# One layer of attention, retention and expert retrieval: a packed scatter, gates applied earlier, wider splits with four buffers and x1 stored in row order

## The chip, the cores and the metric

The kernel runs on one core of one Trainium2 chip. The core has TensorE (PE), VectorE (DVE), ScalarE (ACT), GpSimd (POOL) and SyncE (SP), which work through their own instruction streams and wait for one another on semaphores, a shared SBUF of 128 partitions, a PSUM of eight banks, and 16 DMA engines. The metric is the device time of one execution in microseconds (us); less is better.

## What is computed

One post-norm layer on 256 tokens of width 2048, everything float32. Token mixing comes first, then a retrieval of single-neuron experts (PEER), which is what the change is about:

```python
def peer_ffn(x, w_pq, sub_keys, expert_u, expert_v):
    q = (xt @ w_pq).reshape(n_tok, PEER_HEADS, 2, PEER_HALF)
    scores = jnp.einsum('thcd,hckd->thck', q, sub_keys)
    s_top, i_top = lax.top_k(scores, PEER_TOPK)            # 16 of 128, twice a head
    ...
    best, pos = lax.top_k(cand, PEER_TOPK)                 # 16 of the 256 pairs
    expert_idx = jnp.take_along_axis(cand_idx, pos, axis=-1)
    gate = jax.nn.softmax(best, axis=-1)
    def block(args):                                       # 128 tokens
        u = jnp.take(expert_u, idx_b, axis=0)
        act = jax.nn.gelu(jnp.einsum('thkd,td->thk', u, xb), approximate=False)
        v = jnp.take(expert_v, idx_b, axis=0)
        return jnp.einsum('thk,thkd->td', (g_b * act), v)

def reference(x, ...):
    mix = token_mixer(x, ...)
    x = layer_norm(DEEPNORM_ALPHA * x + mix, ln1_w, ln1_b)
    ffn = peer_ffn(x, ...)
    return layer_norm(DEEPNORM_ALPHA * x + ffn, ln2_w, ln2_b)
```

There are 8 heads with 16 experts each, so 128 experts a token, out of 16384; expert_u and expert_v are 134 MB each.

## The kernel before

All large products run in float32r with each operand split in a high and a low part (high times high, high times low, low times high). For weights, SyncE loads 512 KB pieces into one of four `raw` slots, ScalarE rounds them into `split_hi`, VectorE or GpSimd subtracts into `split_lo`, TensorE multiplies and hands the buffer back by `split_free`. `split_hi` and `split_lo` have four slots of 512 columns.

The stages, in order: the input projection, attention and retention, the output projection and the first norm, which writes `x1_cols`, the queries with w_pq, then the score stage (to 1273 us), the value stage, and the second norm.

*The experts are not gathered but computed densely.* The score stage goes through all 128 tiles of 128 experts, in 64 pairs: U is loaded, transposed by VectorE (`turn_u`), split, and multiplied with all 256 tokens; `add_halves` adds the two halves of a tile's result, `gelu` makes activations, and they stay in SBUF in `wexp` (expert on the partition, token along the row). The tokens are in an inner order so that the last 64 of each row's 256 are the upper half of the second block of tokens; these 64 (`HB`, "own" tokens) are treated apart. For the other 192 (`DENSE`) a dense matrix of gates is built in DRAM: GpSimd scatters one gate for each token and chosen expert into `gate_dram`, which SyncE cleared before, by indirect DMAs with an addition (`scatter`, L1958), one DMA for each of the 128 places of a token in each of the two blocks FULL (128 tokens) and PART (its first 64). Then GpSimd loads the gates of a pair of tiles (`load_gates`, L1982, three slots) and multiplies them onto `wexp` (`apply_gates`, L1990).

The value stage goes through the same tiles: for tiles 0 to 123 (`value_tile`) V is loaded in halves of 1024 columns (`v_half`, L366), split by quarters of 512, and multiplied with the split gates-times-activations (`wsplit`), five matmuls of 128x512 a quarter (three for FULL, two for PART), which accumulate in all eight PSUM banks. The last four tiles are held in buffers of their own (`end_hi`, `end_lo`, `wend`) and finished bank by bank.

The own 64 tokens are done by gathering: their activations go to DRAM (`store_act`, L421, in SyncE's queue, four pairs late), GpSimd gathers them again by the chosen experts, four columns at a time (`load_acts`, L2006), weighs them with their gates (`weigh`, L2014), and gathers the chosen rows of V (`load_row`, L1999, 128 rows of 8 KB, two for each token, three slots); VectorE adds each to `row_sum` in two halves of 1024 columns (L1751). There are 64 such steps. At the start of the value stage `row_sum` gets x1 of these tokens, times alpha.

x1 is stored to DRAM in one DMA in the column order in which it is computed (`x1_dram`, L412), in which 32-element runs are interleaved. It comes back in natural order by DMAs with 128-byte pieces: eight for `row_sum` (L441) and sixteen for `x1_back` (L463).

Order is set by hand: each engine's stream is the order of the code, and each DMA waits in the queue of the engine that issues it. In SyncE's queue the loads of V stand behind the last four pairs' `store_act` and the eight loads into `row_sum`:

```python
for pair in range(PAIRS - STORE_LAG, PAIRS):
    store_act(pair)
sp.wait_ge(split_free, Q_V + SPLITS)
...                                                        # 8 DMAs into row_sum
v_pairs(1, END_LOADS)
```

## Time and profile before

| | us |
|---|---|
| median of 3 runs | 1972.63 (1971.11 to 1980.1) |
| the profiled execution | 1977.53 |
| its span | 1975.7 |
| TensorE busy | 1887.2 (96%) |
| VectorE busy | 1600.8 (81%) |
| ScalarE busy | 1031.9 (52%) |
| GpSimd busy | 1002.3 (51%) |
| moved by DMA | 480.54 MB, mean 243 GB/s |

A share of busy time is a mean over stages with different limits; windows of the trace give the shares stage by stage. Matmuls overlap in the trace: one of 128x512 is shown with 0.39 us but the next starts sooner, so the pace is read from start times. A window's count takes in matmuls that reach over its edge.

### The profile page before, as it was taken

What the parts mean: (1) busy time and instruction counts of PE and PEld (TensorE: products, weight loads), DVE (VectorE), ACT (ScalarE), POOL (GpSimd) and SP (SyncE); (2) the same over time, 40 slices, a digit from 0 to 9 for tenths busy, and PEclk for the clock granted to TensorE, in tenths of its full rate; (3) what the DMA queues carried; (4) which work ended last, traced back from release to release, by engine and by line L of the source; (5) the groups of instructions that cost most, each with busy time, mean ns of one, the idle gap of its engine ahead of it and who ended that gap; (6) DMA issues with size and microseconds to landing.
All of it is one profiled execution on the core that took longest, in us unless ns stands there. A gap on an engine that the chain in (4) does not pass through costs nothing.

```text
span 1975.7 us, 36205 instructions
## 1 busy us (share of the span) xinstructions
PE 1887.2 (96%) x9326; PEld 1574.4 (80%) x9326; DVE 1600.8 (81%) x2538; ACT 1031.9 (52%) x2098; POOL 1002.3 (51%) x770
## 2 busy tenths in 40 slices
PE   9999999999999999999999999979989998888995
PEld 7888888887888888888888888867767777666784
DVE  4555776766889889999999999769889988876886
ACT  4455555544655554444454454445555555444563
POOL 0000330200889998888888887544644644442213
PEclk9999999999999999999999999989999999998997
DMA  7788775676587787999999999989999999999984
GB/s 252 234 278 277 233 234 159 198 221 177 172 203 192 188 205 178 195 193 194 195 193 195 194 194 201 264 260 352 335 326 334 350 339 342 345 280 285 326 299 137
DMA packets 321029, 480.54 MB, mean 243 GB/s; under 512 B 92880, under 2 KB 224112, under 8 KB 312080
## 3 DMA queue, kind: packets, MB, share of 16 engines
q1 hardware_dynamic: 276816, 400.01, 67.7%
q0 software_dynamic: 44160, 79.95, 15.2%
q8 instruction: 18, 0.29, 0.1%
q14 instruction: 35, 0.29, 0.1%
HBM read 453.41 MB, written 25.26 MB: 242 GB/s over the span
## 4 chain that ended last, share of the span: by engine, by line
PE 66%; issue 12%; POOL 11%; DMA 4%; DVE 4%; SPq 2%; ACT 1%; POOLq 0%; ACTq 0%; DVEq 0%
PE ps L754 24%; PE ps L760 12%; PE ps L507 9%; PE ps L509 9%; PE ps L508 9%; POOL rows L1999 3%; DMA raw<-in_expert_v 3%; POOL wexp L1990 3%; POOL picked_act L2006 3%; POOL gates L1982 2%; DVE split_lo L1227 1%; SPq L463 1%; PE ps L795 1%; PE ps L794 1%; SPq L441 1%
## 5 line engine op out<-in xcount | busy, mean ns | idle before, releaser
L1227 DVE TENSOR_TENSOR split_lo<-raw,split_hi 128x512 fp32r<-128x512 f32 x800 | 585.0, 755 | 269.0 <-ACT split_hi L851 267.3
L851 ACT ACTIVATE split_hi<-raw 128x512 fp32r<-128x512 f32 x840 | 518.3, 629 | 533.7 <-PE ps L509 218.9
L754 PE MATMUL ps<-act_both,split_hi 128*128 128x512 f32 x2048 | 513.2, 392 | 0.0
L754 PEld LDWEIGHTS ps<-act_both,split_hi 128*128 128x128 f32 x2048 | 368.6, 189 | 65.6
L1958 POOL DMA_INDIRECT gate_dram<-pick_n,places x256 | 380.4, 1486 | 78.1 <-issue 77.8
L1062 ACT ACTIVATE split_hi<-ps 128x512 fp32r<-128x512 f32 x368 | 209.3, 595 | 260.9 <-PE ps L760 259.4
L760 PEld LDWEIGHTS ps<-act_both,split_lo 128*128 128x128 f32 x2048 | 279.5, 190 | 19.9
L760 PE MATMUL ps<-act_both,split_lo 128*128 128x256 f32 x2048 | 285.8, 282 | 0.0
L507 PE MATMUL ps<-split_hi,act_both 128*128 128x512 f32 x688 | 274.7, 399 | 2.0 <-DVE act_both L1240 1.5
L509 PE MATMUL ps<-split_hi,act_both 128*128 128x512 f32 x688 | 268.7, 391 | 0.0
L508 PE MATMUL ps<-split_lo,act_both 128*128 128x512 f32 x688 | 268.0, 390 | 0.0
L507 PE MATMUL ps<-split_hi,wsplit 128*128 128x512 f32 x496 | 206.2, 416 | 62.1 <-DVE split_lo L1227 60.4
L1493 DVE TENSOR_TENSOR split_lo<-ps,split_hi 128x512 fp32r<-128x512 f32 x368 | 242.7, 679 | 15.1 <-ACT split_hi L1062 10.4
L1999 POOL DMA_INDIRECT rows<-in_expert_v,picked x64 | 92.2, 1441 | 296.7 <-DVE row_sum L1751 291.5
L1507 DVE STREAM_TRANSPOSE ps<-raw 128x1024 f32<-128x1024 f32 x184 | 231.6, 1259 | 7.8 <-DMA raw<-in_expert_u 1.3
L508 PE MATMUL ps<-split_lo,wsplit 128*128 128x512 f32 x496 | 196.8, 397 | 0.0
L509 PE MATMUL ps<-split_hi,wsplit 128*128 128x512 f32 x496 | 196.4, 396 | 0.0
L794 PE MATMUL ps<-split_hi,wsplit 128*128 128x512 f32 x496 | 196.0, 395 | 0.0
L795 PE MATMUL ps<-split_lo,wsplit 128*128 128x512 f32 x496 | 195.5, 394 | 0.0
L1938 POOL TENSOR_TENSOR split_lo<-u_cols,split_hi 128x512 fp32r<-128x512 f32 x144 | 184.8, 1310 | 19.6 <-ACT split_hi L1062 18.9
L507 PEld LDWEIGHTS ps<-split_hi,wsplit 128*128 128x128 f32 x496 | 94.6, 191 | 113.0 <-DVE split_lo L1227 95.9
L1751 DVE SCALAR_TENSOR_TENSOR row_sum<-rows,picked_w,row_sum 128x1024 f32<-128x1024 f32 x128 | 166.2, 1298 | 9.2 <-issue 8.7
(210 smaller groups left out, 2216.1 us busy)
## 6 DMA issues: line engine op xcount, KB each, us to landing
raw<-in_expert_u SPq DMA_DIRECT2D x1024, 128.0 KB
raw<-in_expert_v SPq DMA_DIRECT2D x256, 512.0 KB
raw<-in_w_in SPq DMA_DIRECT2D x112, 512.0 KB
gate_dram<-zeros SPq DMA_DIRECT2D x32, 512.0 KB, 6.1
raw<-in_w_out SPq DMA_DIRECT2D x32, 512.0 KB
raw<-in_w_pq SPq DMA_DIRECT2D x128, 128.0 KB
gates<-gate_dram POOLq DMA_DIRECT2D x64, 192.0 KB, 7.0
act_dram<-wexp SPq DMA_DIRECT2D x64, 64.0 KB
```

The costliest lines, as they stand in the source:

```text
L507: nc.tensor.matmul(acc, l_hi, r_hi, start=first, stop=False)
L508: nc.tensor.matmul(acc, l_hi, r_lo, start=False, stop=False)
L509: return nc.tensor.matmul(acc, l_lo, r_hi, start=False, stop=last)
L754: return nc.tensor.matmul(ps[:, bank, :], split_hi[:, q % SPLITS, i * P:(i + 1) * P], act_both[:, k, :, :].rearrange("p a t -> p (a t)"), ...
L760: return nc.tensor.matmul(ps[:, bank, 0:SEQ], split_lo[:, q % SPLITS, i * P:(i + 1) * P], act_hi[:, k, :], start=False, stop=False)
L794: nc.tensor.matmul(acc, both, r_hi, start=first, stop=False)
L795: return nc.tensor.matmul(acc, both, r_lo, start=False, stop=last)
L851: nc.scalar.activation(split_hi[:, q % SPLITS, :], raw[:, q // 2, q % 2, :], ACT.Copy).then_inc(hi_ready, 1)
L1227: vec.tensor_tensor(split_lo[:, q % SPLITS, :], raw[:, q // 2, q % 2, :], split_hi[:, q % SPLITS, :].bitcast(f32), ALU.subtract).then_inc( ...
L1493: vec.tensor_tensor(split_lo[:, q % SPLITS, :], ps[:, 4 + q % 4, :], split_hi[:, q % SPLITS, :].bitcast(f32), ALU.subtract).then_inc(lo_re ...
L1507: vec.transpose(dst.rearrange("p a (c g i) -> p g (a c) i", g=4, i=32), raw[:, k, :, :].rearrange("p a (b c q) -> p (a b) c q", b=2, c=8)) ...
L1958: eng.indirect_dma_start(gate_dram, bass.IndirectOffsetOnAxis(ap=places[0:own, b, k:k + 1], axis=0), pick_n[0:own, 2, b, k:k + 1], None, c ...
```

## The change

It has six parts.

1. *Scatter.* For the PART block the gates of heads' places 8 to 15 are moved to the free partitions 64 to 127 (`PACKED`), so a head needs eight scatters of 128 partitions instead of sixteen of 64. The gate matrix in DRAM has rows of 192 instead of 256, and 24 clearing DMAs instead of 32.
2. *Gates.* `APPLIED_AHEAD` is 48 pairs instead of 16, ahead of the row gathers in GpSimd's stream.
3. *Own activations.* `add_halves` writes to `halves`, not `wexp`; ScalarE makes `gelu` in two pieces and issues the store of the own 64 columns itself, one for each tile. `wexp` is 192 wide.
4. *Splits of V.* ScalarE and VectorE split units of 1024 columns in `v_hi`, `v_lo`, four slots each, and two tiles' weights at a time; `wsplit` has four slots. The loads wait for `v_lo_ready`.
5. *Rows.* Four slots for the gathered rows, each added in one instruction of 2048 columns. `row_sum` begins with the first product, without x1; the scaling and the two clearings on GpSimd are gone, and x1 of the own tokens comes into `x1_back` with the rest.
6. *x1.* It is stored in row order by sixteen DMAs and comes back by three.

```diff
-ZEROS = 32
+ZEROS = 24
+PACKED = TOPK // 2
-ROW_SLOTS = 3
+ROW_SLOTS = 4
+UNIT, UNITS = 2 * COLS, 4
-APPLIED_AHEAD = 16
-STORE_LAG = 4
+APPLIED_AHEAD = 48
...
-            sp.dma_start(x1_dram, x1_cols[:, :, :]).then_inc(x1_out, 16)
+            for b in range(TB):
+                for h in range(2):
+                    for r in range(ROWS):
+                        piece = x1_cols[:, b, h * 1024:h * 1024 + 1024]
+                        sp.dma_start(x1_rows[:, b, h, r, :, :], strided(piece)[:, r, :, :]).then_inc(x1_out, 16)
...
-                v_half(k // 2, k % 2, k)
-            for pair in range(PAIRS - STORE_LAG, PAIRS):
-                store_act(pair)
-
-            sp.wait_ge(split_free, Q_V + SPLITS)
-            sp.wait_ge(x1_out, 16)
-            for h in range(2):
-                cols = slice(h * 1024, h * 1024 + 1024)
-                natural = row_sum[0:HB, cols].rearrange("p (r c q) -> p r c q", r=ROWS, c=8)
-                for r in range(ROWS):
-                    sp.dma_start(natural[:, r, :, :], strided(x1_dram[HB:P, PART, cols])[:, r, :, :]).then_inc(own_in, 16)
+                v_unit(k // 2, k % 2, k)
...
-                        sp.wait_ge(lo_ready, i * 8 + (Q_V + 2 * n + 2 - 2 * RAWS))
-                        v_half(i * 2 + n // 2, n % 2, n)
+                        sp.wait_ge(v_lo_ready, i * 4 + (n + 1 - RAWS))
+                        v_unit(i * 2 + n // 2, n % 2, n)
...
-            for b in range(TB):
-                to_rows, of_rows = (slice(HB, P), slice(0, HB)) if b == PART else (slice(0, P), slice(0, P))
-                for h in range(2):
-                    v_pairs(END_LOADS + 3 + 2 * (2 * b + h), END_LOADS + 5 + 2 * (2 * b + h))
...
-                    for r in range(ROWS):
-                        sp.dma_start(natural[:, r, :, :], strided(x1_dram[of_rows, b, cols])[:, r, :, :]
-                                     ).then_inc(x1_in, 16)
-            v_pairs(END_LOADS + 3 + 4 * TB, HELD_AT // 2)
+            v_pairs(END_LOADS + 3, END_LOADS + 6)
+            sp.wait_ge(x1_out, X1_OUT)
+            sp.dma_start(x1_back[:, FULL, :], x1_dram[:, FULL, :]).then_inc(x1_in, 16)
+            v_pairs(END_LOADS + 6, END_LOADS + 9)
+            sp.dma_start(x1_back[HB:P, PART, :], x1_dram[0:HB, PART, :]).then_inc(x1_in, 16)
+            sp.dma_start(x1_back[0:HB, PART, :], x1_dram[HB:P, PART, :]).then_inc(x1_in, 16)
+            v_pairs(END_LOADS + 9, HELD_AT // 2)
...
+            def store_act(pair, t, bank):
+
+                n = pair * 2 + t
+                act.wait_ge(own_gelu, n + 1)
+                act.wait_ge(gelu_done, n + 1)
+                nc.scalar.dma_start(act_tiles[:, bass.ds(n, 1), :].rearrange("p a t -> p (a t)"),
+                                    halves[:, bank, DENSE:SEQ]).then_inc(act_out[bank], 16)
...
+            def split_w(pair):
+
+                slot, j = pair % 2 * 2, 2 * pair
+                act.wait_ge(applied, pair + 1)
+                if pair == 1:
+                    for bank in range(4):
+                        act.wait_ge(act_out[bank], 16 + 8 * PAIRS)
...
+            def split_v(unit):
+
+                slot = unit % UNITS
+                act.wait_ge(v_raw[slot], unit // RAWS * 16 + 16)
+                if unit >= UNITS:
+                    act.wait_ge(v_free, unit - UNITS + 1)
+                nc.scalar.activation(v_hi[:, slot, :], raw[:, slot, :, :].rearrange("p a b -> p (a b)"), ACT.Copy
+                                     ).then_inc(v_hi_ready, 1)
...
+                    if (n == 1 or n == 3 and pair % 12 == 8) and pair > FIRST_STEP and done < STEPS:
+                        add_row(done)
+                        done += 1
...
+                    per_head = (TOPK, PACKED)
+
                     def scatter(h, b):
 
-                        own = HB if b == PART else P
-                        for k in range(h * TOPK, (h + 1) * TOPK):
+                        for k in range(h * TOPK, h * TOPK + per_head[b]):
...
-                    pool.wait_ge(split_free, Q_V + SPLITS)
-                    for j in range(ROW_SLOTS):
+                    pool.wait_ge(v_free, 1)
+                    for j in range(2):
                         load_row(j)
-                    eng.memset(row_sum[HB:P, :], 0.0).then_inc(own_ready, 1)
-                    pool.wait_ge(own_ready, 1)
-                    pool.wait_ge(own_in, 16 * 2 * ROWS)
-                    eng.tensor_scalar(row_sum[0:HB, :], row_sum[0:HB, :], ALPHA, None, ALU.mult).then_inc(own_ready, 1)
-                    pool.wait_ge(act_out, 16 * PAIRS)
-                    load_acts(0)
+                    for bank in range(4):
+                        pool.wait_ge(act_out[bank], 16 + 8 * PAIRS)
+                    for k in range(2):
+                        load_acts(k)
+                    for j in range(2, ROW_SLOTS):
+                        load_row(j)
                     weigh(0)
```

SyncE's stream where x1 is stored, before (`x4` at a row's end is four such instructions, ISA and REGISTER_ALU are waits and counting):

```order
L337 DMA raw<-in_w_out 128x2x512 x14
L349 DMA raw<-in_w_pq 32x2x512 x32
L412 DMA x_dram<-x_cols 128x4096
L413 UNCONDITIONAL_BRANCH
L413 ISA
L349 ISA
L349 DMA raw<-in_w_pq 32x2x512
```

and now:

```order
L349 DMA raw<-in_w_out 128x2x512 x14
L361 DMA raw<-in_w_pq 32x2x512 x32
L428 DMA x_dram<-x_cols 128x8x32 x16
L429 UNCONDITIONAL_BRANCH
L429 ISA
L361 ISA
L361 DMA raw<-in_w_pq 32x2x512
```

The loads of the next group of w_pq stand behind sixteen DMAs where they stood behind one.

SyncE's stream from the last loads of U to the loop over V, before (L366 loads V, L421 stores activations):

```order
L426 COMPARE_AND_BRANCH
L366 DMA raw<-in_expert_v 128x1024 x4
L421 DMA act_dram<-wexp 128x2x64 x4
L441 DMA row_sum<-x_dram 64x8x32 x8
L444 UNCONDITIONAL_BRANCH
L444 ISA
L366 ISA
L366 DMA raw<-in_expert_v 128x1024
```

and now:

```order
L434 COMPARE_AND_BRANCH
L378 DMA raw<-in_expert_v 128x1024 x4
L441 UNCONDITIONAL_BRANCH
L441 ISA
L378 ISA
L378 DMA raw<-in_expert_v 128x1024
```

Nothing stands any more between the first four loads of V and the loop.

VectorE's stream in the value stage, before, for two tiles with two half rows:

```order
L1738 TENSOR_TENSOR wsplit<-wexp,wsplit 128x192
L1227 TENSOR_TENSOR split_lo<-raw,split_hi 128x512 x2
L1751 SCALAR_TENSOR_TENSOR row_sum<-rows_107,picked_w,row_sum 128x1024
L1227 TENSOR_TENSOR split_lo<-raw,split_hi 128x512 x2
L1738 TENSOR_TENSOR wsplit<-wexp,wsplit 128x192
L1227 TENSOR_TENSOR split_lo<-raw,split_hi 128x512 x2
L1751 SCALAR_TENSOR_TENSOR row_sum<-rows_107,picked_w,row_sum 128x1024
L1227 TENSOR_TENSOR split_lo<-raw,split_hi 128x512 x2
```

and now, for three tiles with the first product and the next row:

```order
L1759 TENSOR_TENSOR wsplit<-wexp,wsplit 128x2x192
L1766 TENSOR_TENSOR v_lo<-raw,v_hi 128x1024 x2
L1775 TENSOR_SCALAR row_sum<-rows_109,picked_w 128x2048
L1766 TENSOR_TENSOR v_lo<-raw,v_hi 128x1024 x2
L1759 TENSOR_TENSOR wsplit<-wexp,wsplit 128x2x192
L1766 TENSOR_TENSOR v_lo<-raw,v_hi 128x1024 x2
L1778 SCALAR_TENSOR_TENSOR row_sum<-rows_110,picked_w,row_sum 128x2048
```

Two tiles took twelve instructions of which the longest had 1024 columns; now they take six, and one of them has 2048.

## Rows read from the trace of the kernel before

**Rows 1.** window: busy us of PE, PEld, DVE, ACT, POOL; clock, DMA share, GB/s

```profile
1000.00:1100.00 100.00, 100.00 (x574) 88.02 (x574) 95.70 (x127) 48.95 (x108) 82.92 (x57) 1.00 0.93 194
```

**Rows 2.** waits, 800 to 1200 us: engine and line <- releaser: us, times, longest

```profile
ACT split_hi L1062 <- PE ps L760: 201.3, 142, 1.5
```

**Rows 3.** the same windows over four stretches of the value stage

```profile
1273.60:1300.00 26.40, 13.91 (x53) 11.00 (x52) 8.94 (x15) 8.10 (x20) 13.26 (x8) 0.74 0.82 261
1300.00:1740.00 440.00, 408.88 (x1717) 317.49 (x1716) 386.04 (x519) 243.31 (x516) 221.76 (x198) 1.00 0.93 333
1740.00:1840.00 100.00, 82.59 (x318) 64.20 (x316) 69.43 (x98) 44.69 (x94) 24.64 (x22) 0.90 0.89 279
1840.00:1932.00 92.00, 90.96 (x398) 74.03 (x397) 78.99 (x123) 57.65 (x127) 17.64 (x14) 1.00 0.88 316
```

**Rows 4.** PE in order of time: start us, us, engine line op [idle before]

```profile
1273.57 0.40 PE L507 MATMUL ps<-split_hi,wsplit 128*128 128x512 f32 x1
...
1282.43 0.39 PE L795 MATMUL ps<-split_lo,wsplit 128*128 128x512 f32 x1
1295.31 0.80 PE L507 MATMUL ps<-split_hi,wsplit 128*128 128x512 f32 x1 [12.49 <-DVE split_lo L1227]
...
1932.18 0.40 PE L794 MATMUL ps<-end_hi,wend 128*128 128x512 f32 x1
```

**Rows 5.** SyncE's DMA queue in order of time, where the value stage starts

```profile
1266.47 9.21 SPq L421 DMA_DIRECT2D act_dram<-wexp  x4
1275.78 13.26 SPq L441 DMA_DIRECT2D row_sum<-x_dram  x8
1289.41 35.06 SPq L366 DMA_DIRECT2D raw<-in_expert_v  x17
```

**Rows 6.** waits, 1300 to 1740 us

```profile
ACT split_hi L851 <- DMA raw<-in_expert_v: 92.4, 54, 4.0
...
PE ps L507 <- DVE split_lo L1227: 29.5, 34, 3.5
```

**Rows 7.** groups by line, 1840 to 1900 us: busy, mean ns | idle before

```profile
L795 PE MATMUL ps<-split_lo,wsplit 128*128 128x512 f32 x51 | 19.9, 390 | 0.0
...
L1999 POOL DMA_INDIRECT rows<-in_expert_v,picked x7 | 11.1, 1583 | 40.9 <-DVE row_sum L1751 40.9
```

**Rows 8.** POOL in order of time: a scatter of each block, gate products

```profile
789.02 1.55 POOL L1958 DMA_INDIRECT gate_dram<-pick_n,places  x1 [0.30 <-issue]
...
796.07 1.42 POOL L1958 DMA_INDIRECT gate_dram<-pick_n,places  x1 [0.30 <-issue]
...
1227.41 1.01 POOL L1990 TENSOR_TENSOR wexp<-wexp,gates 128x384 f32<-128x384 f32 x1 [1.69 <-DMA gates<-gate_dram]
...
1270.77 1.04 POOL L1990 TENSOR_TENSOR wexp<-wexp,gates 128x384 f32<-128x384 f32 x1
```

**Rows 9.** groups by line, whole kernel

```profile
L1982 POOL DMA_DIRECT2D gates<-gate_dram x64 | 49.6, 776 | 25.5 <-POOL wexp L1990 18.9 <-issue 6.3 <-ACT wexp L1076 0.3
...
L1150 ACT ACTIVATE wsplit<-wexp 128x64 fp32r (+1 forms) x124 | 30.4, 245 | 0.0
```

**Rows 10.** SyncE's queue and ACT in order of time, around the store of x1

```profile
468.71 0.43 SPq L412 DMA_DIRECT2D x_dram<-x_cols  x1
...
476.95 0.63 ACT L851 ACTIVATE split_hi<-raw 128x512 fp32r<-128x512 f32 x1 [0.67 <-PE ps L509]
479.89 1.15 ACT L851 ACTIVATE split_hi<-raw 128x512 fp32r<-128x512 f32 x2 [2.31 <-DMA raw<-in_w_pq]
```

**Rows 11.** one line's instructions: duration ns min/median/max, first and last start

```profile
L463 SPq DMA_DIRECT2D x_back<-x_dram x16: 382/754/3666, 1737.5 to 1816.4; - x16
```

**Rows 12.** DMA queues, packets, MB, share: 1500-1600, 1740-1840, 1000-1100 us

```profile
q1 hardware_dynamic: 5760, 20.97, 57.5%
...
q1 hardware_dynamic: 17166, 18.41, 61.7%
...
q0 software_dynamic: 6273, 0.03, 16.2%
```

More of the change, by code:

```diff
@@ L1170, in _ @@
[L1170 to L1173 removed]
+            def split_w(pair):
[4 more added lines that the diff above has]
+                        act.wait_ge(act_out[bank], 16 + 8 * PAIRS)
+                    act.wait_ge(score_free, NT + 2)
+                if pair >= 2:
+                    act.wait_ge(v_free, 4 * pair - 4)
+                nc.scalar.activation(wsplit[:, slot:slot + 2, HID:HID + HB], wexp[:, j:j + 2, P:DENSE], ACT.Copy)
+                nc.scalar.activation(wsplit[:, slot:slot + 2, HI0:HI0 + DENSE], wexp[:, j:j + 2, 0:DENSE], ACT.Copy
+                                     ).then_inc(w_hi, 2)
@@ new lines, in _ @@
+            split_w(0)
+            for unit in range(3):
+                split_v(unit)
+            add_halves(PAIRS - 1, 1, 3)
+            split_v(3)
+            done = 0
+            for pair in range(1, HELD_AT // 2):
+                split_w(pair)
+                for n in range(4):
+                    split_v(4 * pair + n)
+                    if (n == 1 or n == 3 and pair % 12 == 8) and pair > FIRST_STEP and done < STEPS:
+                        add_row(done)
+                        done += 1
```

344 lines of the change are left out of this document (160 added, 184 removed).

## The prediction

> **What bounds the kernel now.** I first read the windows. From the token mixing to the end of the score stage TensorE is busy all the time, here for 100 us of 100 [rows 1], and ScalarE in that stage waits for TensorE to give back split buffers, 142 times in 400 us, 201.3 us in all [rows 2]. So until 1273 us only something that starves TensorE changes the end. Then the value stage. It runs from the matmul at 1273.57 to the first one of the held tiles at 1932.18, 658.6 us [rows 4], for 124 tiles x 4 column quarters x 5 matmuls = 2480. The first 40 of them run without a gap, 1273.57 to 1282.43, so one takes 8.86 / 39 = 0.227 us [rows 4], and 2480 take 563 us. The stage thus loses 95 us. The windows say where, taking 0.227 us from the span for each matmul [rows 3]: 26.4 - 53 x 0.227 = 14.4 us in the transition, 440 - 1717 x 0.227 = 50 us in the long middle, 100 - 318 x 0.227 = 28 us from 1740 to 1840, and 1.6 us in the last 92.
>
> Each loss has its own cause. The transition is SyncE's queue: four stores of the held-back activations take it 9.21 us, eight strided x1 loads for row_sum 13.26 us, and only at 1289.41 come further loads of V [rows 5]; TensorE stands for 12.49 us and its next matmul takes 0.80 us instead of 0.39 [rows 4], the granted clock of that window being 0.74 [rows 3]. In the middle ScalarE waits 92.4 us for V to land and TensorE 29.5 us for the low half [rows 6], with the DMA engines at 0.93 and 333 GB/s [rows 3]; split buffers of one tile only (4 x 512 columns) turn each late load into a stop. From 1740 to 1840 x1 comes back in 128-byte pieces: the queue moves 17166 packets where a window of 5760 carried more bytes [rows 12].
>
> **The change, part by part.** The sum is made against the profiled execution, 1977.53 us, whose span is 1975.7; the median of the runs shown is 1972.63, 4.9 us lower, and I take the difference off that median.
>
> *Packed scatter.* FULL scatters go every 1.55 + 0.30 us, PART ones every 1.42 + 0.30 [rows 8]. Before, 128 x 1.85 + 128 x 1.72 = 457 us of GpSimd; now 128 x 1.85 + 64 x 1.85 = 355 us. That is 102 us off a queue that TensorE doesn't wait for; it buys time for the next step. The two small moves that pack the lists cost GpSimd some us ahead of it, which the 102 us contain.
>
> *48 pairs of gates applied in the score stage instead of 16.* The first product now is at 1227.41 and would be at 1125 + 3 for the packing moves = 1128. Fifteen pairs took 1270.77 - 1227.41 = 43.4 us, 2.9 us a pair [rows 8]; 47 x 2.9 = 136, so the 48th is at 1264, before the rows may start at 1274. The pair's gates are now one contiguous run, which can only help. Cost on the path: nothing, covered by 10 us; if the pace were slower see the rival. It takes 32 x (1.02 + 0.78) us of GpSimd work [rows 8, 9] and 32 x 0.197 = 6.3 MB of loads out of the value stage, in which 16 pairs are left of 48.
>
> *Own activations stored by ScalarE.* Per tile one more activation on 64 columns, at most 0.25 us [rows 9], and a DMA issue, between zero and the 0.78 us that GpSimd takes for one [rows 9]. ScalarE idles 1.42 us at a time, twice a tile [rows 2], so up to 1.03 us fits. Zero. SyncE's four late stores leave its queue; instead ScalarE waits, ahead of the third tile's weights, for the last store to land, with the next value splits behind it.
>
> *x1 stored in row order.* Now sixteen DMAs of 128-byte pieces go out where one stood at 468.71 [rows 10], 2 x 2 x 4 x 1024 = 16384 pieces. No row shows such a store. The nearest are the loads of the same pieces: from 1740 to 1840 the queue has 61.7% of 16 engines x 100 us = 987 us for 18.41 MB; 12288 packets are x1's 128-byte ones (16 DMAs [rows 11], 8 of 1024 and 8 of 512 pieces, 1.57 MB), the other 16.84 MB cost 920 / 20.97 = 43.9 us a MB as in the window with V alone [rows 12], 739 us; (987 - 739) / 12288 = 20 ns each. 16384 x 20 ns / 16 = 20.5 us in which the queue does nothing else; issuing them takes SyncE 16 x 0.75 = 12 us meanwhile [rows 11]. The 2 MB store before took 2 x 43.9 / 16 = 5.8 us of the engines. Behind it wait the w_pq loads of the next group. ScalarE got the first of them at 479.89, after 2.31 us of waiting [rows 10]; four split buffers of 3 x 2 matmuls x 0.227 = 1.36 us hide 5.4 us counted from the split at 476.95, less 1.4 us for both splits: 480.9. So there is 1 us of cover left and 20.5 - 5.8 = 14.7 us more: TensorE stands for 14 us there, plus 2 us at the lower clock, as after 12.49 us in the transition, and 2 us for loads that start late after SyncE's issuing: **+18 us**. Bounds: 0 (a store whose pieces merge) and +36 (41 ns a piece, as the 4-byte scatters: 16.2% x 1600 / 6273 [rows 12]). I take the 20 ns, the same piece size and path.
>
> The Trainium skill, "DMA: Bandwidth & Descriptors", section Specifications, says that transfers under 512 B make the engine read, modify and write. No row has a plain store of such pieces. By that rule the store would lie nearer the scatters' price, and the sum would be 18 us later; it is the third rival below.
>
> *Transition.* The eight loads (13.26 us) and the stores (9.21 us) are gone from SyncE's queue. What is late next is ScalarE's wait for the last store. It issues that about 5 us after TensorE starts on values, the store lands in some 3 us, then weights and a split on both engines 3 us: 1285, where TensorE wants the third tile at 1273.57 + 40 x 0.227 = 1282.6. I take 4 us (0 to 14.4) for 14.4.
>
> *Wide splits, four buffers of 1024.* The splits may now run two tiles ahead of TensorE instead of one. VectorE's work per tile isn't longer: the same columns in half as many instructions; it was 386 us busy of 440 [rows 3]. DMA then sets the pace or TensorE does. Before, in 1840 to 1900 with rows coming one in 8.6 us and no gates, 51.5 quarters of 5 x 0.227 us fill 58.4 of 60 us [rows 7]: 2.7% lost even with the shallow buffers. Over 563 us that is 15 us. I add 3 us for the 16 remaining pairs of gates. Bounds: 8 us (half, as from the deeper buffers) and 57 us (bytes at the middle's rate, below).
>
> *x1 read back in whole rows.* The 12288 small pieces and their issue time go; 28 us in that window becomes part of the 2.7%. The cleared upper half and the scaling of row_sum on GpSimd go too; they were beside other work. The tail after the last load keeps its order: 0.
>
> Value stage: 563 + 4 + 15 + 3 = 585 us for 658.6: -74. Store of x1: +18. Together -56: 1972.6 - 56 = **1917 us**.
>
> **Rivals.** *The store costs next to nothing* (the engines merge pieces, or the loads slip past): +2 or so, 1901 us. For it: before, the 2 MB store delayed nothing on TensorE. Against: 1 us of cover [rows 10].
>
> *DMA stays the bound in the value stage.* It needs 132 MB of V, 67 of rows, 3 of gates, 4 of x1 and norm weights, 206.5 MB. At the middle's 333 GB/s [rows 3] that is 620 us: -39 + 18, 1952 us. For it: a share of 0.93. Against: late loads let the engines idle, too, and the 768-byte gate packets and 128-byte pieces that lowered the rate go.
>
> *The store at 41 ns a piece:* +36 - 74: 1935 us.
>
> *Slower: the gates don't get done in time.* VectorE's queue holds the first row product after pair 3's second split, near 1298 us, with all later splits behind it; its weights need GpSimd's gates finished, then 16 us of gathers (8 x 1.25 and landing). GpSimd must be done by 1282, at 3.3 us a pair. Past that each us is a us of TensorE's, once its 9 us of lead are used up. It loses the whole gain of 56 from (1282 + 9 + 56 - 1128) / 47 = 4.7 us a pair; at 5.3 it would be 1377, 30 us slower than before: 2003 us. For it: u loads hold the DMA engines at 0.93 [rows 1]. Against: 2.9 us in the same company [rows 8].
>
> **How the numbers follow.** Forecast 0.48, store for nothing 0.13, dear store 0.13, DMA bound 0.14, slower 0.05, something unnamed 0.07. The likeliest time is 1917. The range leaves out 2 in 10: the slower case, part of the DMA case and the unnamed; with the 8 us bound of the split term and no store cost it would begin at 1892, and it ends at 1950. Faster by over 0.5% (under 1962.8; half a per cent is about what a measurement of this kernel can tell from no change): the first four, 0.88. Within: 0.06. Slower: 0.06.
>
> **What would show it.** The profile of the changed kernel should have a stop of TensorE of 10 to 20 us near 480 to 500 us behind w_pq loads; scatters that end near 1117 us on its clock before that delay; 48 gate products ended before the value stage; under 5 us idle where the third value tile starts; a value stage of 570 to 600 us with 340 to 370 GB/s and hardly a wait for the low half; no dip where x1 returns. A value stage above 610 us with DMA near 0.95, or row products that wait for weights, would prove me wrong there; no stop near 490 would prove the store term wrong.

## The result and the profile after

| | kernel before | changed kernel |
|---|---|---|
| median of 6 runs each (us) | 1974.01 (1968.40 to 1980.10) | 1958.18 (1952.26 to 1962.60) |
| ratio, 95% interval | | 0.9917 (0.9889 to 0.9946) |
| profiled execution / its span (us) | 1977.53 / 1975.7 | 1952.83 / 1951.0 |
| last matmul of the sub-key scores | 564.0 | 573.1 |
| first matmul of the value stage | 1273.57 | 1285.65 |
| first matmul of the held tiles | 1932.18 | 1905.75 |
| value stage | 658.6 | 620.1 |
| from the held tiles to the end | 43.5 | 45.2 |

The change gains 16 us by the medians where I had forecast 56. I took the forecast off 1972.6, the median then known, and the time came out 41 us above 1917 and outside the range. In the spans: +9.1 up to the last sub-key score, +3.0 in the score stage, -38.5 in the value stage, +1.7 behind it: -24.7. The profiled execution is one of the shortest of the changed kernel's.

The first 9.1 us are the store of x1. SyncE's timeline (start, duration of the group, line, operation, count), then ScalarE's and TensorE's:

```profile
469.10 13.86 SPq L428 DMA_DIRECT2D x_dram<-x_cols  x16
483.33 17.12 SPq L361 DMA_DIRECT2D raw<-in_w_pq  x31
...
488.09 1.15 ACT L843 ACTIVATE split_hi<-raw 128x512 fp32r<-128x512 f32 x2 [10.13 <-DMA raw<-in_w_pq]
...
489.59 0.77 PE L500 MATMUL ps<-split_hi,act_both 128*128 128x512 f32 x1 [6.87 <-DVE split_lo L1247]
```

The next w_pq load was issued at 483.33, when SyncE had issued all sixteen stores. ScalarE got the w_pq piece at 488.09, where [rows 10] had it at 479.89 after 2.31 us; TensorE stood for 6.87 us and resumed with a matmul of 0.77 us instead of 0.39, at 1.2 GHz instead of 2.4. TensorE's window (span, busy, count, granted clock, DMA share, GB/s; the share adds up the times of packets and can pass 1), with the small pieces in the engines:

```profile
480.00:500.00 20.00, 13.13 (x56) 0.83 1.04 216
```

The last sub-key score says how much of this stayed (least, median and longest duration in ns, first and last start):

```profile
L717 PE MATMUL ps<-keys_t,q_t x64: 270/275/275, 501.8 to 573.1; 128*128 128x128 f32 x64
```

In the score stage TensorE is busy, but with fewer matmuls than the 115 per 20 us that it makes when nothing is late. In these windows (columns: span, then busy us and count of PE, PEld, DVE, ACT, POOL, the granted clock, the share of the DMA engines, GB/s) gate loads run beside those of U:

```profile
1160.00:1180.00 20.00, 20.00 (x115) 17.57 (x114) 17.13 (x24) 10.43 (x26) 10.18 (x14) 1.00 1.12 241
1180.00:1200.00 20.00, 20.00 (x112) 17.03 (x112) 17.10 (x24) 9.53 (x23) 10.50 (x13) 1.00 1.11 246
1200.00:1220.00 20.00, 19.76 (x109) 16.53 (x108) 17.51 (x26) 10.34 (x25) 10.36 (x14) 1.00 1.11 258
```

The start of the value stage, in the timeline of all engines (a time in brackets is idle time ahead of the instruction, and what ended it):

```profile
1289.08 0.34 ACTq L1079 DMA_DIRECT2D act_dram<-halves  x1
...
1297.23 0.31 ACT L1165 ACTIVATE wsplit<-wexp 128x128 fp32r<-128x128 f32 x1 [7.29 <-DMA act_dram<-halves]
...
1300.30 0.77 PE L500 MATMUL ps<-v_hi,wsplit 128*128 128x512 f32 x1 [5.06 <-DVE v_lo L1766]
```

The last activation store was issued at 1289.08, and ScalarE waited for its landing until 1297.23. TensorE stood for 5.06 us, against 12.49 in [rows 4], and with the matmuls at the lower clock behind the stop the transition cost 7.7 us (14.8 in the kernel before), taken from the start times of the first 60 matmuls.

The long middle, which answers to [rows 3] and [rows 6]: first the window, then ScalarE's waits in it (us in total, times, longest):

```profile
1300.00:1740.00 440.00, 424.50 (x1781) 333.78 (x1781) 346.31 (x271) 210.09 (x267) 167.30 (x146) 0.99 0.93 336
...
ACT v_hi L1175 <- DMA raw<-in_expert_v: 218.7, 105, 5.4
ACT v_hi L1175 <- PE ps L788: 10.5, 12, 2.7
```

1781 matmuls where [rows 3] had 1717, the DMA share 0.93 as before, the rate 336 GB/s for 333. ScalarE waits for V 218.7 us, more than the 92.4 of [rows 6], and hardly for TensorE. It has free split buffers now, and no data to fill them. Where x1 comes back the dips are still there, with 43 matmuls to be had in each of these windows of TensorE:

```profile
1740.00:1750.00 10.00, 6.36 (x26) 0.95 0.96 393
...
1780.00:1790.00 10.00, 7.32 (x29) 1.00 0.70 249
```

One thing more has changed in the matmuls themselves. Four that follow one another without a stop, in the kernel before and then in the changed one:

```profile
1850.65 0.39 PE L507 MATMUL ps<-split_hi,wsplit 128*128 128x512 f32 x1
1850.88 0.39 PE L508 MATMUL ps<-split_lo,wsplit 128*128 128x512 f32 x1
1851.11 0.39 PE L509 MATMUL ps<-split_hi,wsplit 128*128 128x512 f32 x1
1851.33 0.39 PE L794 MATMUL ps<-split_hi,wsplit 128*128 128x512 f32 x1
...
1850.99 0.39 PE L500 MATMUL ps<-v_hi,wsplit 128*128 128x512 f32 x1
1851.22 0.39 PE L501 MATMUL ps<-v_lo,wsplit 128*128 128x512 f32 x1
1851.45 0.40 PE L502 MATMUL ps<-v_hi,wsplit 128*128 128x512 f32 x1
1851.69 0.39 PE L787 MATMUL ps<-v_hi,wsplit 128*128 128x512 f32 x1
```

Three steps take 0.68 us before and 0.70 us now. Between stops the kernel before keeps 0.227 us a matmul through the whole value stage (the median of its intervals), and the changed kernel, like all kernels below, 0.2333 us, from its first 40 on. So the 2480 matmuls take 563 us before and 579 us now: the change has cost 16 us there.

So the forecast of 340 to 370 GB/s and 570 to 600 us had failed, and "DMA stays the bound", with 620 us, had the right number. Whether for the right reason the experiments had to say.

### The profile page after: what moved, and what is told of

Its sections match the earlier page's. It is cut to its first block, busy times and chain, and to the rows that moved or that the text cites. A ratio compares the mean times of both kernels' runs of the same rounds, so it can differ in the third digit from the quotient of the medians.

```text
span 1951.0 us, 34519 instructions
## 1 busy us (share of the span) xinstructions
PE 1884.4 (97%) x9326; PEld 1574.0 (81%) x9326; DVE 1530.6 (78%) x2154; ACT 998.5 (51%) x1840; POOL 888.8 (46%) x705
## 4 chain that ended last, share of the span: by engine, by line
PE 60%; DMA 21%; DVE 11%; issue 3%; ACT 3%; SPq 2%; POOL 0%; DVEq 0%; ACTq 0%
PE ps L747 19%; DMA raw<-in_expert_v 16%; PE ps L753 10%; PE ps L500 9%; PE ps L502 9%; PE ps L501 9%; DVE v_lo L1766 5%; DMA raw<-in_expert_u 5%; DVE row_sum L1778 2%; ACT v_hi L1175 2%; PE ps L788 1%; PE ps L787 1%; DVE ps L1527 1%; SPq L428 1%; SPq L369 1%
## 5 line engine op out<-in xcount | busy, mean ns | idle before, releaser
L1175 ACT ACTIVATE v_hi<-raw 128x1024 fp32r<-128x1024 f32 x248 | 259.5, 1057 | 311.8 <-DMA raw<-in_expert_v 298.5
L1766 DVE TENSOR_TENSOR v_lo<-raw,v_hi 128x1024 fp32r<-128x1024 f32 x248 | 305.8, 1252 | 132.7 <-ACT v_hi L1175 127.5
L1247 DVE TENSOR_TENSOR split_lo<-raw,split_hi 128x512 fp32r<-128x512 f32 x304 | 232.3, 771 | 170.9 <-ACT split_hi L843 169.8
L843 ACT ACTIVATE split_hi<-raw 128x512 fp32r<-128x512 f32 x344 | 216.2, 631 | 236.9 <-PE ps L502 222.5
L1964 POOL DMA_INDIRECT gate_dram<-pick_n,places x192 | 296.0, 1542 | 60.2 <-issue 60.2
L2011 POOL DMA_INDIRECT rows<-in_expert_v,picked x64 | 76.9, 1202 | 354.6 <-DVE row_sum L1778 335.6
L500 PE MATMUL ps<-v_hi,wsplit 128*128 128x512 f32 x496 | 200.5, 404 | 29.0 <-DVE v_lo L1766 28.5
L787 PE MATMUL ps<-v_hi,wsplit 128*128 128x512 f32 x496 | 196.9, 397 | 0.0
L501 PE MATMUL ps<-v_lo,wsplit 128*128 128x512 f32 x496 | 196.8, 397 | 0.0
L502 PE MATMUL ps<-v_hi,wsplit 128*128 128x512 f32 x496 | 196.8, 397 | 0.0
L788 PE MATMUL ps<-v_lo,wsplit 128*128 128x512 f32 x496 | 196.8, 397 | 0.0
```

The source lines that it names most:

```text
L500: nc.tensor.matmul(acc, l_hi, r_hi, start=first, stop=False)
L501: nc.tensor.matmul(acc, l_hi, r_lo, start=False, stop=False)
L502: return nc.tensor.matmul(acc, l_lo, r_hi, start=False, stop=last)
L787: nc.tensor.matmul(acc, both, r_hi, start=first, stop=False)
L1175: nc.scalar.activation(v_hi[:, slot, :], raw[:, slot, :, :].rearrange("p a b -> p (a b)"), ACT.Copy).then_inc(v_hi_ready, 1)
L1247: vec.tensor_tensor(split_lo[:, q % SPLITS, :], raw[:, q // 2, q % 2, :], split_hi[:, q % SPLITS, :].bitcast(f32), ALU.subtract).then_inc( ...
```

## The experiments

Three theories of what holds up the value stage went into them. A: the DMA engines carry what they can, 206 MB at 333 GB/s. B: the row sums of 2048 columns on VectorE (2344 ns each) hold up the low halves. C: the four raw slots are too few, because a slot is asked for again only when its low half is made. I give for each run the total with its ratio to the kernel before, and from its trace the score stage (last sub-key score to first value matmul) and the value stage. The kernel before was timed again beside each group of runs, with medians of 1973.9 to 1978.9 us, so totals of different runs are best compared by their ratios. One trace says little about a few us of the value stage: x1_plain, rows3, early_w and x1_spread, which leave its work and its loads of V as they are, took 616.6 to 625.2 us beside the 620.1.

| kernel | total, us | ratio (95%) | score stage | value stage |
|---|---|---|---|---|
| before | 1973.9 to 1978.9 | 1 | 709.6 | 658.6 |
| changed | 1958.2 | 0.9917 (0.9889 to 0.9946) | 712.6 | 620.1 |
| x1_plain | 1944.3 | 0.985 (0.981 to 0.989) | 714.4 | 616.6 |
| no_rows | 1915.8 | 0.9697 (0.9663 to 0.973) | 709.7 | 587.2 |
| small_adds | 1940.7 | 0.982 (0.9788 to 0.9852) | 716.2 | 612.0 |
| ahead16 | 1974.5 | 0.9987 (0.997 to 1.0004) | 709.7 | 637.0 |
| deep_raw | 1925.2 | 0.975 (0.9714 to 0.9786) | 710.9 | 591.5 |
| rows3 | 1954.9 | 0.9889 (0.985 to 0.9929) | 710.4 | 623.5 |
| raw5 | 1927.8 | 0.9753 (0.9724 to 0.9783) | 722.8 | 593.6 |
| units2 | 2037.7 | 1.0307 (1.0265 to 1.0349) | 713.9 | 698.8 |
| early_w | 1957.8 | 0.9895 (0.9853 to 0.9937) | 709.7 | 625.2 |
| x1_spread | 1944.5 | 0.9846 (0.9808 to 0.9884) | 709.6 | 623.4 |
| combined | 1911.2 | 0.9651 (0.9622 to 0.968) | 727.1 | 585.5 |
| combined32 | 1904.3 | 0.9624 (0.9586 to 0.9662) | 709.7 | 587.6 |
| combined16 | 1903.7 | 0.9622 (0.9585 to 0.9659) | 712.9 | 587.2 |
| combined_x1 | 1902.2 | 0.9639 (0.9604 to 0.9674) | 713.5 | 579.8 |

**The store of x1 (x1_plain).** The store is one DMA again, in the old column order, and is read back as if it were in row order.

```
-for b in range(TB): for h in range(2): for r in range(ROWS):
-    sp.dma_start(x1_rows[:, b, h, r, :, :], strided(piece)[:, r, :, :])
+sp.dma_start(x1_dram, x1_cols[:, :, :])
```

> The changed kernel with x1 stored in one DMA of whole 16 KB partitions, as before, and read back as if it were in row order (so the rows of x1 that enter the last sum are permuted). It measures the store alone. In the trace of the changed kernel the stage behind the store runs about 9 us later than before. Theory (the 16384 pieces and SyncE's 16 issues hold up the next w_pq loads): 9 us faster than the changed kernel, 1949 us, ratio to the kernel before 0.987, and no stop of TensorE of more than 3 us between 480 and 500 us. My prediction's price would give 18 us, 1940. Rival (the delay there comes from something else, the store is free): 1958.

```profile
469.29 0.42 SPq L424 DMA_DIRECT2D x_dram<-x_cols  x1
...
L713 PE MATMUL ps<-keys_t,q_t x64: 270/275/275, 493.2 to 564.5; 128*128 128x128 f32 x64
```

The last sub-key score is back at 564.5, 8.6 us earlier than in the changed kernel. The ratios, 0.985 and 0.9917, are 13 us apart, with intervals that touch; the trace says where 9 of them are, and not where the rest is. By the traces the store costs about 9 us.

**Fewer bytes (no_rows).** Row gathers after the fourth are left out, and VectorE's waits for them; the row sums are still made, from the first four rows.

```
+    return                                     # in load_row, for j >= ROW_SLOTS
     eng.indirect_dma_start(rows[j % ROW_SLOTS][:, :], None, v_rows, ...)
```

> The changed kernel without the gathers of V rows from row 4 on: VectorE still makes all 64 row sums, from the four rows that were loaded (the sum is wrong). 63 of the 206 MB of the value stage go, no work of an engine does. Theory A (the DMA engines set the pace of the value stage): the stage, 620 us in the changed kernel, falls to 575 us or less (563 for the matmuls and 7 to 12 for the transition), total 1913, ratio 0.969. Theory B (the row sums of 2.34 us on VectorE hold up the low halves, and with them the raw slots): it stays at 605 to 620 us, total 1945 to 1958. Theory C (four raw slots are too few for the latency of a load, whatever the bytes): between 595 and 620, V loads still waited for in over 100 us of ScalarE's time.

```profile
1400.00:1500.00 100.00, 100.00 (x430) 80.47 (x429) 86.22 (x65) 52.52 (x65) 35.21 (x26) 1.00 0.73 236
1500.00:1600.00 100.00, 100.00 (x431) 80.42 (x430) 82.17 (x66) 52.02 (x65) 19.66 (x15) 1.00 0.68 222
...
ACT v_hi L1175 <- PE ps L788: 239.4, 215, 2.7
...
ACT v_hi L1175 <- DMA raw<-in_expert_v: 28.8, 21, 3.2
```

The time falls near A's 1913, and B is out as the main cause: all row sums are made, and TensorE never waits in the middle. The stage, 587.2 us, lies outside all three forecasts (575 or less, 605 to 620, 595 to 620), since I had put its matmuls at 563 us. The windows count 430 in 100 us with those that reach over an edge; by the start times they are 0.2333 us apart, so 2480 take 579 us, and the other 8 to 9 us are the transition. But less traffic also makes each load land sooner, so A and C are not told apart yet.

**Short row sums (small_adds).** Each row sum covers 64 columns instead of 2048.

```
-vec.scalar_tensor_tensor(out=row_sum[:, :], in0=row, scalar=weight, in1=row_sum[:, :], ...)
+vec.scalar_tensor_tensor(out=row_sum[:, 0:64], in0=row[:, 0:64], scalar=weight, in1=row_sum[:, 0:64], ...)
```

> The changed kernel with each row sum cut from 2048 columns to 64: VectorE loses 63 blocks of 2.34 us, the DMA traffic stays (the row sum is wrong from column 64 on). Theory A (DMA engines): within 5 us of the changed kernel, 1953 to 1958, value stage 613 to 620 us. Theory B (VectorE's row sums hold up the low halves): value stage 575 to 595 us, total 1915 to 1935. Theory C (few raw slots): a slot comes free earlier by 2.3 us once in four, so a little, 605 to 612 us.

612.0 us: 8 us less with the same bytes, below all of the five kernels named above the table; by the ratios the total is 19 us less. A had allowed 613 at the least, B wanted under 595. It fits C, in which a row sum delays the release of a raw slot, but only just at the edge of its range (605 to 612).

**Gates back in the value stage (ahead16).**

```
-APPLIED_AHEAD = 48
+APPLIED_AHEAD = 16
```

> The changed kernel with 16 instead of 48 pairs of gates applied in the score stage, as before the change; 6.3 MB of gate loads go back to the value stage, and from the score stage, in which the trace shows about 3 us lost while the DMA engines' share is 1.05 to 1.12. Theory A (bytes at 333 GB/s): value stage 19 us longer, score stage 3 us shorter, total 1974, ratio 1.000. If the value stage isn't bound by bytes: 1955 to 1960, and the score stage's 3 us show as a value stage that begins at 1282.6 instead of 1285.65.

The value stage is 16.9 us longer, the score stage 2.9 us shorter, and the total as good as that of before. The early gates are worth about 14 us here. This is what A had forecast (19 us, 3 us, ratio 1.000), so up to here the runs didn't speak against A.

**Six raw slots (deep_raw).** The fourth row slot (8 KB a partition) becomes two raw slots for V.

```
-ROW_SLOTS = 4
+ROW_SLOTS, V_RAWS = 3, 6
-sp.wait_ge(v_lo_ready, i * 4 + (n + 1 - RAWS))
+sp.wait_ge(v_lo_ready, unit + 1 - V_RAWS)
```

> The changed kernel with six raw slots for V instead of four in the value stage; the place for the two comes from the fourth row slot, so rows have three. Same bytes, same work. So far: without the row gathers the value stage took 587 us, of which TensorE ran 430 matmuls per 100 us (0.2326 us each, 577 us for 2480) wherever nothing waited; with them 617 to 620; with short row sums 612. Theory A (the engines are full: share 0.93, 333 GB/s, nothing more to get): stage 614 to 622 us, total 1953 to 1960. Theory C (a slot is asked for again only when VectorE has made its low half, so the queue runs dry for moments; two slots more keep it filled): share 0.97 and more, stage 598 to 607 us, total 1938 to 1945, ScalarE's waits for V down from 298 to under 200 us.

```profile
1400.00:1500.00 100.00, 100.00 (x431) 80.42 (x430) 89.54 (x66) 52.34 (x65) 48.81 (x39) 1.00 0.95 356
...
1600.00:1700.00 100.00, 100.00 (x430) 80.42 (x430) 80.81 (x65) 52.28 (x65) 33.66 (x24) 1.00 0.96 367
...
ACT v_hi L1182 <- PE ps L795: 251.3, 223, 2.3
...
ACT v_hi L1182 <- DMA v_in<-in_expert_v: 12.1, 6, 7.9
```

A has fallen. With the same bytes TensorE runs at its full 430, the engines move 356 and 367 GB/s, and the waits for V go to 12.1 us. The stage of 591.5 us is shorter than C's forecast (598 to 607), though the DMA share in the windows, 0.95 and 0.96, stays under the 0.97 that C had named. The mechanism can be read in the changed kernel's own timeline:

```profile
1550.41 1.06 ACT L1175 ACTIVATE v_hi<-raw 128x1024 fp32r<-128x1024 f32 x1 [3.62 <-DMA raw<-in_expert_v]
...
1551.51 2.47 DVE L1766 TENSOR_TENSOR v_lo<-raw,v_hi 128x1024 fp32r<-128x1024 f32 x2 [1.11 <-ACT v_hi L1175]
...
1552.92 4.58 SPq L378 DMA_DIRECT2D raw<-in_expert_v  x4
...
1559.92 1.06 ACT L1175 ACTIVATE v_hi<-raw 128x1024 fp32r<-128x1024 f32 x1 [4.18 <-DMA raw<-in_expert_v]
```

ScalarE reads a slot at 1550.41, the first of the two low halves is made by 1551.51 + 1.23 = 1552.74, SyncE asks for the next load at 1552.92, and ScalarE gets it at 1559.92, 7.0 us after the request. Once round is 9.51 us. Four slots of 10 matmuls are 4 x 2.33 = 9.3 us of TensorE's work. The round is longer than what it has to cover. That is one round; the mean over the 142 reads from 1350 to 1700 us of the same timeline is 9.81 us, 5% over the 9.33, and 5% of 579 us are 29 of the 34 us that late V costs in the whole stage.

**The other half of that edit, and one slot less (rows3, raw5).** rows3 has three row slots and four raw slots; raw5 three and five.

```
-ROW_SLOTS = 4
+ROW_SLOTS = 3            # raw5: and V_RAWS = 5
```

> The changed kernel with three row slots instead of four and four raw slots for V: the other half of the edit that took the value stage from 620 to 591 us (six raw slots, three row slots). If the raw slots did that (theory C): stage 615 to 630 us, total 1955 to 1968, ScalarE's waits for V 280 us or more. Rival: the fourth row slot keeps one more gather of 1 MB in front of the V loads on the same engines, and it is its absence that helped: stage under 605 us, total under 1943.

> The changed kernel with five raw slots for V, and three row slots. With four (and three row slots) the value stage took 623 us, 0.9889 of the kernel before; with six 591 us, 0.975, TensorE's matmuls being 577. Theory C (a load must be asked for early enough; what counts is how long the ring covers: one slot is 2.33 us of TensorE's work): part of the way, 597 to 610 us, ratio 0.979 to 0.984. Rival (a threshold: a fifth slot already covers the landing, or only the sixth does): 590 to 594 or 618 to 624 us.

```profile
ACT v_hi L1175 <- DMA raw<-in_expert_v: 259.7, 123, 8.0
...
ACT v_hi L1182 <- DMA v_in<-in_expert_v: 52.9, 36, 8.7
```

The first line is rows3's, the second raw5's, both from 1300 to 1850 us. Three row slots change nothing (623.5 us), so the raw slots did it. And the gain isn't gradual: with the fifth slot the stage takes 593.6 us, with the sixth 591.5. My expectation, part of the way for each slot, was wrong here, and the rival that I had named, a fifth slot that is enough, was right. It agrees with the round above: five slots cover 11.7 us.

**Two split buffers (units2).** ScalarE and VectorE may be two units of 1024 columns ahead instead of four, as many columns as before the change.

```
-UNIT, UNITS = 2 * COLS, 4
+UNIT, UNITS = 2 * COLS, 2
```

> The changed kernel with two split buffers of 1024 columns instead of four: as many columns of lead as the four of 512 of the kernel before. My prediction gave the four buffers most of the gain in the middle of the value stage; by that the stage goes back towards its loss before: 30 us and more longer, 650 us, total 1988. Theory C (raw slots set it; ScalarE in the changed kernel waited 298 us for V and 13 us for a split buffer to come free): 620 to 632 us, total 1958 to 1970, with ScalarE's waits for V down and those for TensorE up by about as much.

```profile
ACT v_hi L1175 <- PE ps L788: 252.7, 164, 5.2
ACT v_hi L1175 <- DMA raw<-in_expert_v: 50.9, 25, 4.5
```

Both expectations (650 us, and 620 to 632) failed: 698.8 us, 79 more than the changed kernel and 40 more than the kernel before with the same columns in four pieces. The round again explains it: ScalarE 1.06, VectorE 1.23, TensorE 2.33, and some 1.0 us between them, 5.6 us for two units; 698.8 / 248 = 2.82 us a unit. Wide pieces with as many columns of lead as before would have been a loss. What pieces of 512 columns with twice the buffers would have brought, no run shows.

**Off the stores' way (early_w).** The second pair's weights go where those of the held tiles go later, so that ScalarE needn't wait for the activation stores.

```
+to = wend[:, 2:4, :] if pair == 1 else wsplit[:, slot:slot + 2, :]
-if pair == 1: for bank in range(4): act.wait_ge(act_out[bank], ...)
+if pair == 3: for bank in range(4): act.wait_ge(act_out[bank], ...)
```

> The changed kernel with the second pair's weights put where the end's weights go later, so that ScalarE doesn't wait for the last activation store to land before it makes them (it waits for that at the fourth pair). In the runs so far TensorE stands 5 to 6 us there and its next matmuls run at the lower clock: without the row gathers the stage took 587 us against 577 for its matmuls, so the transition costs 10 us. If that wait is the whole of it: the stage 6 to 10 us shorter, total 1948 to 1952, no idle of TensorE over 2 us before 1310. If the DMA engines set the pace of the stage anyway: 0 to 3 us, since what TensorE gains there it waits for later, 1955 to 1958. GpSimd's own wait for the stores stays in both.

```profile
1280.00:1300.00 20.00, 20.00 (x96) 16.49 (x95) 11.46 (x14) 11.21 (x21) 2.40 (x3) 1.00 0.87 310
1300.00:1400.00 100.00, 90.38 (x373) 68.63 (x372) 76.78 (x58) 45.98 (x59) 60.38 (x53) 1.00 0.89 322
```

TensorE no longer stands in the transition, and makes 373 matmuls in the next 100 us. The time is that of the changed kernel within the interval, as the second expectation had it. By the start times the transition costs 1 us instead of 7.7, and the rest of the stage loses 46 us instead of 34: what is won is waited for later, as long as the ring sets the pace.

**Stores of x1 spread (x1_spread).** One store behind each fourth w_pq load.

```
+for g in range(1, G_PQ):
+    by_rows(g, True, (lambda kk, g=g: x1_piece_out((g - 1) * 8 + kk)) if g < 3 else None)
```

> The changed kernel with its sixteen stores of x1 spread over the next two groups of w_pq loads, one behind each fourth load, instead of all in one row ahead of them. The store as one plain DMA gave 13 us by the medians (0.985 against 0.9917) and moved the start of the value stage by 6.8 us in the trace. Theory (SyncE's 14 us of issuing and the pieces in one burst starve TensorE): 6 to 9 us faster than the changed kernel, 1949 to 1952, no stop of TensorE over 2 us between 480 and 540 us. Rival (the engines need the time for the pieces wherever they stand, and the w_pq stage has no slack): 1956 to 1960, with several short stops instead of one.

```profile
L719 PE MATMUL ps<-keys_t,q_t x64: 270/275/275, 493.2 to 564.5; 128*128 128x128 f32 x64
```

The last sub-key score starts at 564.5, as with the plain store. The same small pieces, spread, delay nothing. The total, too, is as good as with the plain store (0.9846 and 0.985), 14 us under the changed kernel's, of which the trace again places 9.

**All three (combined), and fewer early gates (combined32, combined16).** The three edits are the six raw slots, the second pair's weights off the stores' way, and the spread stores of x1.

```
-APPLIED_AHEAD = 48
+APPLIED_AHEAD = 32       # combined16: 16
```

> The three edits together on the changed kernel: six raw slots for V, the second pair's weights out of the store's way, x1 stores spread. If they add up as the theories say (-15, -8, -8): 1927, ratio 0.976. If the DMA engines are full in the value stage (theory A): only the spread stores count, 1950.

> The three edits together (six raw slots, the second pair's weights out of the stores' way, x1 stores spread), with 32 pairs of gates applied in the score stage instead of 48. In the traces so far the score stage loses 0 to 15 us of TensorE once gate loads run beside the u loads (DMA share 1.10 to 1.12 there, 0.73 without), most in the run with 48 pairs whose value stage began at 1290.97. Theory (it is those loads; six raw slots have room for 3 MB more): the value stage begins 2 to 8 us earlier and is 0 to 6 us longer; total 1903 to 1912 beside 1911 with 48. Rival (bytes decide in the value stage, 3.1 MB at 350 GB/s): 9 us longer, 1915.

> The same with 16 pairs applied in the score stage, as in the kernel before. Theory: the score stage loses nothing, the value stage begins at 1274 to 1276 and is 0 to 10 us longer than 585; total 1900 to 1912. Rival (bytes decide: 6.3 MB at 350 GB/s): 603 us, 1922.

```profile
ACT split_hi L1066 <- DVE ps L1541: 64.2, 39, 2.7
```

I had expected 1927 of combined, from 15, 8 and 8 us. The gains measured one by one, 33 us (deep_raw), 14 (x1_spread) and nothing (early_w), add up to the 1911.2 that it reached, although its profiled execution, 1920.5, lost 17 us in the score stage: there ScalarE waited 64.2 us (1120 to 1285 us) for VectorE's transposes, which waited for U. With 48 early pairs the score stage took 709.6 to 727.1 us in eleven profiled executions of the same code of that stage; with 16 or 32 709.7 to 713.5 in four, which hints at the gate loads but doesn't say what decides in one execution. In the value stage the 16 or 32 pairs moved back cost nothing once the ring is deep (587.2, 587.6): bytes didn't decide. Between 16, 32 and 48 the intervals of the totals overlap or touch, and I can't rank them.

**Where x1 comes back (combined_x1).** In the three combined kernels and in deep_raw, where little else waits any more, ScalarE waited some 8 us for V soon after the two loads of x1 by half the partitions. combined_x1 is combined32 with these two loads cut into four, and V loads between them. The rows of combined32:

```profile
1714.39 0.54 SPq L465 DMA_DIRECT2D x_back<-x_dram  x1
1714.97 0.60 SPq L466 DMA_DIRECT2D x_back<-x_dram  x1
...
1737.22 1.06 ACT L1188 ACTIVATE v_hi<-v_in 128x1024 fp32r<-128x1024 f32 x1 [8.07 <-DMA v_in<-in_expert_v]
```

```
-sp.dma_start(x1_back[HB:P, PART, :], x1_dram[0:HB, PART, :])
-sp.dma_start(x1_back[0:HB, PART, :], x1_dram[HB:P, PART, :])
+for n in range(4):
+    sp.dma_start(x1_back[to, PART, cols], x1_dram[of, PART, cols])      # 64 partitions x 1024 columns
+    v_pairs(END_LOADS + 9 + 2 * n, END_LOADS + 11 + 2 * n)
```

> The three edits together with 32 pairs applied in the score stage, and the two last loads of x1 (64 partitions x 8 KB each, back to back) cut into four of 64 partitions x 4 KB, with eight V loads behind each. With them as they are, ScalarE waits 8.07 us for V near 1737 us, and the rate falls to some 240 GB/s for about 15 us after them. Theory (these two loads go slowly and hold up the V loads behind them in the same queue): no wait for V of over 4 us from 1700 to 1800 us, value stage 578 to 583 us for 587.6, total 1896 to 1901. Rival (what is slow is x1 coming back from the chip's memory by any cut, or the row gathers): the stall is only spread, 586 to 590 us, total 1904.

```profile
1700.00:1800.00 100.00, 100.00 (x431) 80.43 (x430) 80.66 (x66) 52.02 (x66) 32.77 (x25) 1.00 0.99 360
...
ACT v_hi L1191 <- DMA v_in<-in_expert_v: 5.0, 3, 2.0
```

The stall is gone, and the value stage is 579.8 us where its matmuls take 579. The total, 1902.2, lies within the interval of combined32's, as 8 us of one stage under a spread of 10 us in the score stage would. Whether it was the cut, the distance between the loads, or both, this run doesn't tell.

These kernels beat both of the case: combined16 and combined32 by 3.8% and combined_x1 by 3.6% against the kernel before.

## Why the prediction was wrong

**The middle of the value stage** is the step that failed, in two terms that were each 16 us too small. The measured 620.1 us are 579 for the matmuls at 0.2333 us, 8 for the transition and 34 for late V; I had 563, 4 and 15 + 3.

*Late V: 34 us for 18.* The stretch I had taken as typical, 1840 to 1900 us in [rows 7], was the end of the stage, with hardly a gate or small piece beside V. I never worked out whether four raw slots cover the time from request to landing, though the split buffers got just that question. The runs put it in place of my term: the round of the four slots takes 9.81 us for 9.33 of TensorE's work, and a fifth or sixth slot takes the stage to 593.6 and 591.5 us.

*The floor: 579 us for 563.* I read 0.227 us rightly off the first 40 matmuls of the kernel before, and it holds there to the end of the stage; but I carried it over into a kernel in which TensorE reads other buffers, and there it is 0.2333. Why, no run tests. The trace says that it goes with what is read and not with the execution: products that read `split_hi` and `split_lo` keep 0.227 us in the earlier stages of the changed kernel, and those that read `held_hi` and `held_lo` take 0.233 in both kernels. The held tiles at the end read buffers of the same shapes by the same instructions in both kernels, only from other places in SBUF, and go from 0.227 to 0.233 us. That points at the places of the buffers, but it isn't shown.

A value stage above 610 us was my own sign of being wrong there. In the spans the stage is 35 us over my sum, the score stage 3 and the tail 2, and the store 9 under it: 31 us of the 40 by which the medians miss it. The other 9 are that the profiled execution of the changed kernel is one of its shortest and that of the kernel before one of its longer ones.

**DMA as the bound** gave 620 us for 620.1, and 1952 for the total, by luck: the mechanism isn't there. 333 GB/s was not what the engines can carry but what four requests at a time fetch; with six it was 356 and 367 in the windows of deep_raw. My argument against the rival, that late loads let the engines idle too, was right; nothing in the change makes them less late.

**The four buffers** are needed by the wide pieces: with two the stage is 79 us longer. The bound of 57 us for the unknown split term would have held the truth (34); the value chosen in it didn't.

**The transition:** right in mechanism (the wait for the last store), 8 us for my 4. The store took 8.2 us from issue to the end of the wait, where I had put 3, and restarting at the lower clock (0.77 us a matmul) came on top. The term had a bound of 14.4.

**The store of x1:** right in place and kind, 9 us for 18. The price was too high: the trace has the 16384 packets of 128 bytes at 14.1 ns each in the mean, 14.4 us of 16 engines, where I had 20 ns and 20.5 us. SyncE's issuing took as long, 13.86 us, where I had it hidden under the pieces; which of the two held up the next load, one burst doesn't tell. It was issued at 483.33, and ScalarE had it 4.8 us later. What I also overlooked is that before, too, the first load landed only 11.2 us after the 2 MB store (479.89 - 468.71), since loads take time to land. So ScalarE got it 8.2 us later than before, where I had 14.7, and 2 + 2 us on top. The dear store, argued from the Trainium skill's "DMA: Bandwidth & Descriptors", section Specifications, would have given 36 us; the runs show no such price here (9 us in one burst, none when spread).

**The early gates:** the pace was right, 47 intervals of 2.96 us for 2.9, and the 48th pair was done in time. But I put their cost on the score stage at nothing, and it is 0 to 17 us, 3.0 in the profiled execution. That their loads share the DMA engines with those of U (share 1.11, and 0.73 to 0.80 in ahead16 once its gates are done) is the likely cause, but it isn't shown: three kernels with 48 pairs lost nothing there. What they save in the value stage, 16.9 us, I had inside the sum without a price of its own.

**"No dip where x1 returns"** was wrong. The small pieces are gone, yet TensorE falls to 26 and 29 matmuls in two windows there, and with the deeper ring one stop of about 8 us is left, behind two loads by 64 partitions.

## What to carry over

For every ring of buffers compare the round (read, release, request, landing) with the number of slots times the consumer's time for one; do it for the load ring as well as for the compute ring, and do it again after each change that moves the bound, since 9.8 us against 9.3 cost 30 us here. A DMA share of 0.93 doesn't prove that bandwidth is the limit: look whether the engine that waits is the one that asks. Take the pace of an engine from start times, and don't count on it when the change gives the engine other buffers to read: 0.006 us more a matmul were 16 us here. And read a burst of small transfers for what stands behind it in the queue, since spread between other loads it can cost nothing.

## What I had not expected of the hardware

The same matmuls of 128x512, each with its weight load, came 0.227 us apart when they read one set of buffers and 0.2333 when they read another, steadily in every execution. Two loads of 64 partitions x 8 KB held up the V loads behind them for 8 us, although they carry no more bytes than two V loads. A small activation store (32 KB) took 8.2 us to land behind deep queues of V loads.
